# The first eight gathers of a second table are sent right behind the first eight of the first

### What does this kernel compute?

```python
def block(xt):
    q = (xt @ wq).reshape(PEER_BLOCK, PEER_HEADS, 2, PEER_DQ // 2)
    s = jnp.einsum('thcd,hckd->thck', q, sub_keys).astype(jnp.float32)
    s1, i1 = lax.top_k(s[:, :, 0], PEER_TOPK)
    s2, i2 = lax.top_k(s[:, :, 1], PEER_TOPK)
    ...
    top, pos = lax.top_k(cand, PEER_TOPK)
    idx = jnp.take_along_axis(cidx, pos, axis=-1)
    gate = jax.nn.softmax(top, axis=-1)
    act = jax.nn.gelu(jnp.einsum('td,thkd->thk', xt, u_tab[idx]).astype(jnp.float32))
    return jnp.einsum('thk,thkd->td', (gate * act).astype(xt.dtype), v_tab[idx])
```

### Which lines change?

GpSimd first sends gathers 0 to 7 of u and then 0 to 7 of v, with no wait between them. From step 8 on it goes through the steps as before, without the v gathers already sent. The waits of the other engines and the buffers are the same.

```diff
                 pool.wait_ge(xl_s, 2)
-                for n in range(NG + LAG):
+                pool.wait_ge(idx_s, 1)
+                for n in range(NU):
+                    gather(ub[n], n, d["peer_u"], u_in[n])
+                for m in range(NV):
+                    gather(vb[m], m, d["peer_v"], v_in[m])
+                for n in range(NU, NG + LAG):
                     if n < NG:
                         pool.wait_ge(idx_s, n // CHUNKS + 1)
-                        if n >= NU:
-                            pool.wait_ge(dot_s, n - NU + 1)
+                        pool.wait_ge(dot_s, n - NU + 1)
                         gather(ub[n % NU], n, d["peer_u"], u_in[n % NU])
                     m = n - LAG
-                    if m >= 0:
-                        if m >= NV:
-                            pool.wait_ge(vmm_s, m - NV + 1)
+                    if m >= NV:
+                        pool.wait_ge(vmm_s, m - NV + 1)
                         gather(vb[m % NV], m, d["peer_v"], v_in[m % NV])
```

### Where does the old version spend its time?

The page is one execution under the profiler, slowest core; times in us unless marked ns, Lnnn a source line. Parts: engine busy times, 40 slices in busy tenths (PEclk is TensorE's granted clock), DMA queues, the critical chain, the costliest instruction groups (busy, mean ns, idle before and its releaser), DMA issues. The chain is left out here.

```text
span 1357.8 us, 25557 instructions; the slowest of 8 cores (1342.1 to 1357.8 us)
## 1 busy us (share of the span) xinstructions
PE 1192.6 (88%) x10408; PEld 795.6 (59%) x10408; DVE 868.0 (64%) x1955; ACT 288.8 (21%) x579; POOL 482.6 (36%) x502
## 2 busy tenths in 40 slices
PE   6789999999988699998898978897979788888877
PEld 4789999999688599998897742321212122222211
DVE  2977627958588889995425365637574657565444
ACT  4320112123596423221313210100000000000000
POOL 0500000000000258871001256565656555665652
PEclk9599999999989799999999779898989889898999
DMA  9835420113355100000643699999999999999995
GB/s 285 286 125 197 175 78 2 48 47 104 130 171 190 31 4 4 4 4 4 214 153 101 240 297 324 284 311 322 306 326 319 317 284 309 325 324 317 331 322 187
DMA packets 76359, 264.81 MB, mean 195 GB/s; under 512 B 12401, under 2 KB 15025, under 8 KB 72275
## 3 DMA queue, kind: packets, MB, share of 16 engines
q0 software_dynamic: 51968, 197.16, 44.7%
q1 hardware_dynamic: 23234, 65.68, 14.9%
q10 hardware_dynamic: 1041, 0.35, 0.1%
HBM read 261.92 MB, written 1.23 MB: 194 GB/s over the span
## 5 line engine op out<-in xcount | busy, mean ns | idle before, releaser
L2597 DVE SCALAR_TENSOR_TENSOR pe_p<-pe_u,pe_xb 128x1024 f32<-128x1024 f32 (+1 forms) x176 | 214.0, 1221 | 236.1 <-issue 150.1
L2351 PE MATMUL pe_acc<-pe_v,pe_ws 128*32 128x512 f32 (+2 forms) x704 | 351.0, 628 | 3.4 <-DVE pe_summed L2617 2.6
L2240 POOL DMA_INDIRECT pe_u<-in_peer_u,pe_idxT x176 | 174.4, 991 | 165.3 <-issue 81.6
L2240 POOL DMA_INDIRECT pe_v<-in_peer_v,pe_idxT x176 | 164.8, 936 | 98.3 <-issue 42.2
L2351 PEld LDWEIGHTS pe_acc<-pe_v,pe_ws 128*32 128x32 f32 (+2 forms) x704 | 64.0, 110 | 196.0 <-issue 194.9
L2321 PE MATMUL pe_xb<-pe_xs,pe_one 128*128 128x512 f32 (+1 forms) x352 | 136.3, 470 | 46.3 <-issue 34.7
L2321 PEld LDWEIGHTS pe_xb<-pe_xs,pe_one 128*128 128x128 f32 (+1 forms) x352 | 55.3, 198 | 190.3 <-issue 131.3
L1679 POOL TENSOR_TENSOR rw_bg<-rw_rw_state,rw_ig 128x256 f32<-128x256 f32 x14 | 11.0, 783 | 302.3 <-DVE rw_kg L1728 301.3
L149 PE MATMUL wp_ps<-h_hi,wp_wh 128*128 128x372 f32 (+1 forms) x216 | 74.4, 345 | 6.5 <-DVE h_lo L399 4.7
L149 PE MATMUL wp_ps<-h_lo,wp_wh 128*128 128x372 f32 (+1 forms) x216 | 73.2, 339 | 0.0
L149 PE MATMUL wp_ps<-h_hi,wp_wl 128*128 128x372 f32 (+1 forms) x216 | 73.1, 338 | 0.0
(11 more groups left out here) (462 smaller groups left out, 2408.4 us busy)
## 6 DMA issues: line engine op xcount, KB each, us to landing
md_w<-in_ada_w POOLq DMA_DIRECT2D x16, 1024.0 KB
nf_w<-in_w_narrow SPq DMA_DIRECT2D x16, 512.0 KB, 4.5
ps_w<-in_peer_wq SPq DMA_DIRECT2D x16, 512.0 KB, 7.9
raw<-in_w_qkv SPq DMA_DIRECT2D x6, 1024.0 KB, 5.0
wp_w<-in_w_wide SPq DMA_DIRECT2D x9, 512.0 KB
wide<-in_xT SPq DMA_DIRECT2D x8, 559.0 KB, 9.5
md_lent<-in_ada_w SPq DMA_DIRECT2D x4, 1024.0 KB
mx_wb<-in_w_br SPq DMA_DIRECT2D x16, 256.0 KB, 6.4
```

The source lines that it names most:

```text
L2240: pool.indirect_dma_start(out=to[0:rows(n)], out_offset=None, in_=table, in_offset=bass.IndirectOffsetOnAxis(ap=idxT[0:rows(n), n:n + 1], ...
L2351: mm = MM(acc[b * BATCH:b * BATCH + size(b), at], wsel[group_of[m] % 2][0:rows(m), i, 0:size(b)], vb[m % NV][0:rows(m), at], start=(k % ST ...
L2597: V.scalar_tensor_tensor(prod[n % 2][0:r], ub[n % NU][0:r], 1.0, xb[n % 2][0:r], ALU.mult, ALU.mult, accum_out=dots[0:r, n:n + 1]).then_in ...
```

### How long did it take before?

| | before |
|---|---|
| median of 3 runs | 1368.55 us (1351.95 to 1384.08) |
| profiled execution, its time | 1359.76 us |
| its span, slowest core (core 3) | 1357.8 us |
| spans of the 8 cores | 1342.1 to 1357.8 us |
| busy: PE / DVE / POOL / ACT | 88% / 64% / 36% / 21% |
| DMA moved | 264.81 MB, mean 195 GB/s |
| of it software queue (the gathers and part of the weights) | 197.16 MB, 44.7% of 16 engines' span |
| L2240 gathers of u and of v | 176 and 176, mean 991 and 936 ns of GpSimd each |

### What happened to the run time?

New time over old: 1.008, so slower.

| | before | after |
|---|---|---|
| median of 20 runs each | 1356.09 us (1349.07 to 1417.44) | 1368.39 us (1358.60 to 1415.86) |
| ratio to before | | 1.008 (95% interval 1.0046 to 1.0114) |
| profiled execution, its time | 1359.76 us | 1358.60 us |
| span of core 3 / spans of the 8 cores | 1357.8 / 1342.1 to 1357.8 us | 1355.4 / 1338.2 to 1356.7 us |

The change makes the kernel 0.8% slower, about 11 us. The medians are of all runs; the ratio leaves out those in which one die ran late at a lower granted clock. The two profiled executions don't show it in their total: that of before lies 4 us above its median, that of after is the fastest of its 20. What moved inside the expert layer they do show.

The account below looks back on a forecast made before the run. From about 750 us to the end the kernel was taken as bound by gathers, with DMA engines full at 319 to 322 GB/s. 1368.55 - 6.5 = about 1362 us, range 1347 to 1377.

Parts of the forecast that it names:

- The gap in the DMA engines and its filling: Start of the gather phase, 755 to 800 us: 11.7 us of DMA time unused, eight v gathers (13.1 us) move in.
- GpSimd's step 20 near 803 us in place of 809.5 us: Gather issue after the start-up: step 20 comes 6.5 us earlier, and the steady state keeps that gain to the end.
- a spacing of 3.23 us between the v gathers: v gathers 0 to 14, 783.6 to 828.8 us: taken to agree with 3.28 us of transfer per step.
- The strongest way to the other side: First steps: v gathers delay u gathers 8 on and query weights, slip up to 13 us, about 1375 us; no chance given.
- the forecast's base: Whole kernel before the change: 1368.55 us, from which the forecast subtracted its 6.5 us gain.

### Why was the prediction wrong?

**The gap in the DMA engines and its filling: right.** Behind the first eight u gathers they stood idle for about 12 us in all, and the v gathers filled the deepest part of that: on core 3 the share there rose from 0.18 and 0.57 to 0.94 and above.

**GpSimd's step 20 near 803 us in place of 809.5 us, and so 6.5 us gained: wrong, and this is the step that failed.** It took idle DMA time in the start-up as time that could be won, and gave no working for the 6.5 us. The gather of v that waits for the first freed buffer left 66.8 us behind the first u gather before and 73.8 us after (core 3), later and not earlier. Its buffer comes free with the first expert matmul, twelve steps in. The forecast itself said that steps 0 to 9 are paced by queries and ranking, and the traces bear that out: dot products 2 to 5 (counted from 0) came 3.2 to 3.4 us apart in both orders with TensorE busy without a gap, and dot product 12 came 37.4 us behind the first one before and 36.1 us after (core 3). With 4.2 MB of weight loads left out, in the order of before, the first expert matmul stayed where it was (60.1 and 58.0 us behind the first u gather on the two dies, against 58.7 and 57.0 us).

The forecast took support from a spacing of 3.23 us between the v gathers, close to the 3.28 us that two gathers take in transfer. That was a misreading. GpSimd on core 3 before, by the timeline:

```profile
782.41 0.94 POOL L2240 DMA_INDIRECT pe_u<-in_peer_u,pe_idxT  x1 [2.30 <-DVE pe_p L2597]
783.62 0.94 POOL L2240 DMA_INDIRECT pe_v<-in_peer_v,pe_idxT  x1 [0.27 <-issue]
785.65 0.94 POOL L2240 DMA_INDIRECT pe_u<-in_peer_u,pe_idxT  x1 [1.10 <-DVE pe_p L2597]
786.86 0.94 POOL L2240 DMA_INDIRECT pe_v<-in_peer_v,pe_idxT  x1 [0.27 <-issue]
...
804.57 0.94 POOL L2240 DMA_INDIRECT pe_u<-in_peer_u,pe_idxT  x1 [1.36 <-DVE pe_p L2597]
805.78 0.94 POOL L2240 DMA_INDIRECT pe_v<-in_peer_v,pe_idxT  x1 [0.27 <-issue]
806.98 0.94 POOL L2240 DMA_INDIRECT pe_u<-in_peer_u,pe_idxT  x1 [0.27 <-issue]
808.19 0.94 POOL L2240 DMA_INDIRECT pe_v<-in_peer_v,pe_idxT  x1 [0.27 <-issue]
```

Up to 804.57 us all but one of its u gathers behind the first eight waited for a dot product (DVE pe_p), not for a transfer, and from there to 813 us it sent gathers 1.2 us apart. The mean of 3.23 us mixes several paces, and up to 813 us none of them is that of the DMA engines. That the extrapolated 809.5 us came close to the 810.6 us of the trace is luck.

The DMA time filled ahead of step 20 came back as idle time around it: shares of 0.37, 0.65 and 0.40 between 810 and 825 us.

**The strongest way to the other side was named, but the forecast didn't go by it.** The forecast kept as its rival that the first steps slip by up to 13 us, with a time of 1375 us. Such a slip happened, of 9.9 us on one die and 5.6 us on the other, and 1368.39 us against 1356.09 us for the kernel before in the same comparison. The 1375 us lie 6.5 us above the forecast's base, where a slip of 13 us with nothing won back would lie 13 us above it, and the sum isn't given. The rival named query weights as the reason; that holds for one die (cores 4 to 7: TensorE waited at most 1.9 us for weights before and 6.7 to 10.5 us after). By the Trainium skill, DMA: Bandwidth & Descriptors, Issuing engines are not separate DMA queues, transfers started by different engines run on the same 16 DMA engines and interleave. The trace of that die agrees: the median from issue to landing of the weights went from 3.8 us to 7.8 us on core 4. On the other die TensorE was held up by something that the forecast didn't have: 10.9 us (core 3) in which matmuls of the token transposes came one by one, although nothing that the profile shows was left to wait for.

**The main cause.** Sixteen gathers sent in one go, 1.21 us apart where a transfer takes 1.64 us, hold back the engines that the first twelve steps depend on. The pair of runs that shows it left out the late weight loads in both orders (one trace each). On the die without a stall the first expert matmul didn't slip (60.1 us before, 58.2 us changed) and the phase was 2.9 us shorter, for all its steps with idle DMA engines; on the stalled die it slipped by 10.3 us and the phase was 8.2 us longer, 7.7 us of it accounted for by the 2.5 MB less that its DMA engines moved in the first 100 us. The slowest core sets the time, and some die was stalled in every trace of the changed kernel. Repeated on another comparison, the changed kernel took 1.0064 of the time of before (1.0039 to 1.0089), with a mean span 8.3 us longer on the die that its trace shows stalled and 1.5 us longer on the other. Two more runs point the same way. With four early v gathers in place of eight the first expert matmul of the stalled die came at 62.8 in place of 68.0 us, and the time was 1.0023 of that of before (0.9971 to 1.0075). The burst sent only after the first dot product moved the hold-up behind that point, and the time was still 1.0058 of that of before (1.0038 to 1.0078, two executions).

**What stays open.** A slip made by 32 extra matmul calls ahead of the first step, in the order of before, gave 1.012 with an interval of 1.0037 to 1.0203, which supports the sign and gives no size. In the first pair of traces the phases are equally long in spite of the slip (597.4 and 596.3 us on the stalled die, 587.9 and 586.4 us on the other). There the DMA engines moved fewer bytes in the first 100 us (266.8 against 286.8 GB/s on the stalled die) and more in every us behind (325.3 against 320.3 GB/s); core 3 before, the longest at 605.9 us, moved 308 GB/s from 1100 to 1200 us against 325 GB/s after. Why that rate differs from one execution to another wasn't looked into; without the late loads it was the same in both orders. The 0.8% rests on the 20 runs, not on that pair.

**The range.** 1347 to 1377 us held the time, but a gain of 0.5% was forecast and a loss of 0.8% came. The forecast's base, 1368.55 us from three runs, lay 12 us above the median of the 20 (1356.09 us); that 1362 us lies only 6 us from the measured 1368.39 us is luck.

### What carries over to other kernels?

Idle DMA time in a start-up is worth something only if the first transfer that waits for a buffer gets to leave earlier. Find what frees that buffer and what paces the steps up to it; if those are compute steps, loading ahead buys little (2.9 us here where nothing was held up). And a burst of gathers isn't free even into idle DMA engines: look at what else starts there (weights, transposes, copies), and see whether their own gaps grow.

### What did the runs show of the hardware?

- While the burst was under way, TensorE on all four cores of one die issued matmuls one by one, 0.7 to 2.9 us apart, with no wait that the profile shows; on the other die not. It was cores 0 to 3 in the first trace and 4 to 7 in the later ones. These come from two chips, each with the same die every time, so the die may be a property of the chip. With the burst sent later ScalarE of that die sat idle too: 11.0 to 12.6 us, on core 6 the last 10.5 us of 12.6 with its input ready.
- With eight u gathers alone, sent at the same 1.21 us, cores 0, 2 and 3 of the kernel before ran the same transposes without such a gap, and core 1 had three (0.86, 0.47 and 1.79 us). The two other kernels in the order of before (one with 32 extra matmul calls ahead of the first step, one without the late weight loads) have such gaps as well, at most 1.4 us per core, and only on cores 4 to 7. So the effect is there in small with eight gathers, on the same die, and grows with the burst: 1.2 to 4.3 us of idle time per core with twelve gathers in one go, 5.2 to 12.0 us with sixteen, on the same chip.
- What holds the engines back wasn't shown. In the 14 us from 764 us on core 3 the DMA records hold gather packets alone, and none of the queue that brings instructions. By the Trainium skill, Runtime: NRT & Kernel Launch, Instruction fetch mechanics, the sequencers bring instructions in 16 KiB blocks by a DMA queue of their own. The trace agrees on the size (83 packets of that queue, 1.36 MB in all). That a block was late is a guess that no run here tested.
